# A hybrid transformer block on eight cores: the order of work in its first stage, and half of the first key block's product moved into it

**Profiler page.** The page is one execution under the profiler, slowest core; times in us unless marked ns, Lnnn a source line. Parts: engine busy times, 40 slices in busy tenths (PEclk is TensorE's granted clock), DMA queues, the critical chain, the costliest instruction groups (busy, mean ns, idle before and its releaser), DMA issues. The chain is left out here.

```text
span 932.8 us, 20059 instructions; the slowest of 8 cores (927.0 to 932.8 us)
## 1 busy us (share of the span) xinstructions
PE 845.3 (91%) x8518; PEld 670.1 (72%) x8518; DVE 589.2 (63%) x1141; ACT 453.1 (49%) x670; POOL 122.7 (13%) x53
## 2 busy tenths in 40 slices
PE   2699999999999999999999999969987785799987
PEld 2478879779779769769769769624655674499976
DVE  2615787677577577677678678424374475278876
ACT  5435463463454455355346246252233355277764
POOL 0322312212112111111211311000034000000000
PEclk9799999999999999999999999998988887778888
DMA  8322312212212113212212112494624861379993
GB/s 250 115 77 83 99 53 88 76 46 85 71 45 89 56 53 84 73 55 81 76 54 81 47 51 81 132 327 167 224 79 135 278 213 46 115 224 329 322 324 134
DMA packets 38088, 117.04 MB, mean 125 GB/s; under 512 B 4048, under 2 KB 5088, under 8 KB 38000
## 3 DMA queue, kind: packets, MB, share of 16 engines
q1 hardware_dynamic: 32224, 103.69, 34.4%
q10 hardware_dynamic: 5776, 12.07, 4.2%
HBM read 115.17 MB, written 5.82 MB: 130 GB/s over the span
## 5 line engine op out<-in xcount | busy, mean ns | idle before, releaser
L735 PE MATMUL banks<-act_hi,w_hi 128*128 128x512 f32 (+1 forms) x528 | 204.7, 388 | 7.3 <-PEq L342 6.8
L737 PE MATMUL banks<-act_hi,w_lo 128*128 128x512 f32 (+1 forms) x528 | 187.3, 355 | 0.0
L736 PE MATMUL banks<-act_lo,w_hi 128*128 128x512 f32 (+1 forms) x528 | 186.6, 353 | 0.0
L199 DVE TENSOR_TENSOR unit_lo<-ring,unit_hi 128x704 fp32r<-128x704 f32 (+1 forms) x114 | 121.2, 1073 | 39.6 <-ACT unit_hi L191 38.0
L191 ACT ACTIVATE unit_hi<-ring 128x704 fp32r<-128x704 f32 (+1 forms) x114 | 103.0, 908 | 60.9 <-PE banks L211 50.8
L676 POOL TENSOR_TENSOR w_lo<-w_raw,w_hi 128x1024 fp32r<-128x1024 f32 x31 | 74.6, 2405 | 428.6 <-ACT w_hi L1000 428.6
L735 PEld LDWEIGHTS banks<-act_hi,w_hi 128*128 128x128 f32 x528 | 99.7, 189 | 36.6 <-issue 16.0
L737 PEld LDWEIGHTS banks<-act_hi,w_lo 128*128 128x128 f32 x528 | 99.7, 189 | 12.0
L736 PEld LDWEIGHTS banks<-act_lo,w_hi 128*128 128x128 f32 x528 | 100.2, 190 | 9.9 <-issue 1.9
L1251 DVE SCALAR_TENSOR_TENSOR state<-banks,chunk_decay,chunk_add 128x64 f32<-128x64 f32 x112 | 31.6, 282 | 85.4 <-PE banks L772 85.4
L1373 DVE TENSOR_TENSOR lane_products<-a_lanes,inverse_lanes 128x126 f32<-128x126 f32 (+22 forms) x248 | 77.7, 313 | 5.4
(11 more groups left out here) (291 smaller groups left out, 1546.1 us busy)
## 6 DMA issues: line engine op xcount, KB each, us to landing
ring<-in_units SPq DMA_DIRECT2D x54, 512.0 KB, 7.1
w_raw<-in_wblocks SPq DMA_DIRECT2D x51, 512.0 KB, 3.8
ring<-in_ffn_units SPq DMA_DIRECT2D x64, 352.0 KB, 5.7
ring<-in_mix_units SPq DMA_DIRECT2D x14, 512.0 KB, 16.4
bias_scratch<-ext_scratch SPq DMA_DIRECT2D x8, 640.0 KB
bias<-bias_scratch ACTq DMA_DIRECT2D x8, 640.0 KB, 4.2
x_tok<-in_x_win SPq DMA_DIRECT2D x8, 512.0 KB, 11.0
b_ring<-in_mix_units SPq DMA_DIRECT2D x8, 512.0 KB, 19.9
```

What stands on the lines that cost most here:

```text
L199: e.nc.vector.tensor_tensor(e.u_wlo[:, k % SPLIT_RING, part], e.ring[:, u % RING, part], e.u_whi[:, k % SPLIT_RING, part].bitcast(F32), AL ...
L735: mm(to, whi[:, s, kt], e.hi[:, kt, cols], start=kt == 0, stop=False)
L736: mm(to, whi[:, s, kt], e.lo[:, kt, cols], start=False, stop=False)
L737: last = mm(to, wlo[:, s, kt], e.hi[:, kt, cols], start=False, stop=kt == KT - 1)
```

**Starting point.**

- median of 3 runs: 934.53 us (933.46 to 935.5)
- the profiled execution: 934.53 us
- its span, slowest core (5): 932.8 us
- spans of the cores: 927.0 to 932.8 us
- TensorE busy: 845.3 us, 91%
- VectorE / ScalarE / GpSimd busy: 63% / 49% / 13%
- first stage, core 5: up to 37.2 us

**Task.**

```
h = rms_norm(x, g_pre_mix)            # x * rsqrt(mean(x*x) + 1e-6) * gain
proj = h @ w_in                       # split into r, k, v, low-rank parts, q, k, v, gates
y_a = rwkv7_time_mix(...)             # token-shifted r, k, v; a recurrence over all tokens
y_b = chunk_attention(q, k, v, rel_bias)
x = x + rms_norm((sigmoid(z_ga) * (y_a @ w_branch_a) + sigmoid(z_gb) * (y_b @ w_branch_b)) @ w_out, g_post_mix)
```

**Patch.** In the first stage:

- SyncE loads weight block 0 ahead of x tiles 6 and 7; weight block 1 stays behind `rel_rev`.
- ScalarE does six squares, then the first four high parts of the first half, the high part of weight block 0, square 6, the other four high parts, square 7, the second root, two high parts of the second half, the high part of weight block 1 and the other six.
- VectorE does the eight low parts of the first half ahead of the extension rows and of the second half's scaling.
- The transposes use six banks in turn (0, 1, 2, 3, 5, 7) and wait for the low part six tiles back; bank 4 is kept for the product.
- TensorE multiplies key block 0 with the first 512 tokens into bank 4 (`first_keys`): four of the eight kt between the two halves, the other four after each second tile of the second half.

In the mixing phase `project` gets its list of spans from outside, and for k0 only the second one: 24 matmuls in place of 48. What is computed, and in which parts, stays the same.

```diff
--- before.py
+++ after.py
@@ -347,18 +347,19 @@
         x_in = [e.sem(f"x_in{i}") for i in range(NT)]
         par_in, rel_in, squared, ms_made, sd_made, rs_made, x_normed, transposed, hi_made, lo_made, ext_made = e.sem(
             "par_in", "rel_in", "squared", "ms_made", "sd_made", "rs_made", "x_normed", "transposed", "hi_made", "lo_made", "ext_made")
-        bank = lambda kt: e.ps[kt % 8]
+        free_banks = (0, 1, 2, 3, 5, 7)
+        bank = lambda g, kt: e.ps[free_banks[(g * KT + kt) % len(free_banks)]]
         cols = lambda g: slice(g * HALF, (g + 1) * HALF)
         block = ctx.enter_context(nc.Block())
 
         @block.sync
         def _(sp):
             for i in range(NT):
+                if i == 6:
+                    sp.dma_start(e.w_raw[:, 0], d["wblocks"][0]).then_inc(e.w_in[0], 16)
                 sp.dma_start(xb[:, i], d["x_win"][i * P:(i + 1) * P, :]).then_inc(x_in[i], 16)
             sp.dma_start(ext[:, 511:511 + REL], d["rel_rev"]).then_inc(rel_in, 16)
-
-            for b in range(SPLITS):
-                sp.dma_start(e.w_raw[:, b], d["wblocks"][b]).then_inc(e.w_in[b], 16)
+            sp.dma_start(e.w_raw[:, 1], d["wblocks"][1]).then_inc(e.w_in[1], 16)
 
             sp.wait_ge(ext_made, 2)
             sp.dma_start(e.ext_d, ext[:]).then_inc(e.ext_out, 16)
@@ -371,25 +372,41 @@
             nc.scalar.preload_act_table_set(SQRT_SET)
             act.dma_start(e.par[:], d["params"]).then_inc(par_in, 16)
             act.dma_start(e.consts[:], d["consts"]).then_inc(e.const_in, 16)
-            for g in range(2):
-                for i in range(4 * g, 4 * g + 4):
-
-                    act.wait_ge(x_in[i], 16)
-                    if i:
-                        act.wait_ge(squared, i)
-                    nc.scalar.activation(junk[:], xb[:, i], ACT.Square, accum_out=st[:, 0, i:i + 1]).then_inc(squared, 1)
+            def square(i):
+                act.wait_ge(x_in[i], 16)
+                if i:
+                    act.wait_ge(squared, i)
+                nc.scalar.activation(junk[:], xb[:, i], ACT.Square, accum_out=st[:, 0, i:i + 1]).then_inc(squared, 1)
+
+            def root(g):
                 act.wait_ge(ms_made, g + 1)
                 nc.scalar.activation(st[:, 1, 4 * g:4 * g + 4], st[:, 0, 4 * g:4 * g + 4], ACT.Sqrt).then_inc(sd_made, 1)
-            act.wait_ge(par_in, 16)
-            for g in range(2):
-                for kt in range(KT):
+
+            def high(g, kts):
+                for kt in kts:
                     act.wait_ge(transposed, g * KT + kt + 1)
                     gain = e.par[:, Q_PRE + kt:Q_PRE + kt + 1]
-                    nc.scalar.activation(e.hi[:, kt, cols(g)], bank(kt), ACT.Copy, scale=gain).then_inc(hi_made, 1)
-
-            for b in range(SPLITS):
+                    nc.scalar.activation(e.hi[:, kt, cols(g)], bank(g, kt), ACT.Copy, scale=gain).then_inc(hi_made, 1)
+
+            def high_of_block(b):
                 act.wait_ge(e.w_in[b], 16)
                 nc.scalar.activation(e.w_hi[:, b], e.w_raw[:, b], ACT.Copy).then_inc(e.w_high, 1)
+
+            for i in range(4):
+                square(i)
+            root(0)
+            square(4)
+            square(5)
+            act.wait_ge(par_in, 16)
+            high(0, range(4))
+            high_of_block(0)
+            square(6)
+            high(0, range(4, KT))
+            square(7)
+            root(1)
+            high(1, range(2))
+            high_of_block(1)
+            high(1, range(2, KT))
 
         @block.vector
         def _(vec):
@@ -402,17 +419,20 @@
                 for i in range(4 * g, 4 * g + 4):
                     nc.vector.tensor_scalar(xb[:, i], xb[:, i], st[:, 0, i:i + 1], None, ALU.mult).then_inc(x_normed, 1)
 
+            def low(g):
+                for kt in range(KT):
+                    vec.wait_ge(hi_made, g * KT + kt + 1)
+                    nc.vector.scalar_tensor_tensor(out=e.lo[:, kt, cols(g)], in0=bank(g, kt), scalar=e.par[:, Q_PRE + kt:Q_PRE + kt + 1],
+                                                   in1=e.hi[:, kt, cols(g)].bitcast(F32), op0=ALU.mult, op1=ALU.subtract).then_inc(lo_made, 1)
+
             scales(0)
+            vec.wait_ge(par_in, 16)
+            low(0)
             vec.wait_ge(rel_in, 16)
             nc.vector.tensor_copy(ext[:, 0:511], ext[:, 511:512].broadcast_to([2 * PAIRS, 511])).then_inc(ext_made, 1)
             nc.vector.memset(ext[:, 511 + REL:EXT], 0.0).then_inc(ext_made, 1)
             scales(1)
-            vec.wait_ge(par_in, 16)
-            for g in range(2):
-                for kt in range(KT):
-                    vec.wait_ge(hi_made, g * KT + kt + 1)
-                    nc.vector.scalar_tensor_tensor(out=e.lo[:, kt, cols(g)], in0=bank(kt), scalar=e.par[:, Q_PRE + kt:Q_PRE + kt + 1],
-                                                   in1=e.hi[:, kt, cols(g)].bitcast(F32), op0=ALU.mult, op1=ALU.subtract).then_inc(lo_made, 1)
+            low(1)
 
         @block.gpsimd
         def _(pool):
@@ -423,16 +443,32 @@
 
         @block.tensor
         def _(pe):
+            def transpose_rows(g, kt):
+                n = g * KT + kt
+                if n >= len(free_banks):
+                    pe.wait_ge(lo_made, n - len(free_banks) + 1)
+                for t in range(4):
+                    last = nc.tensor.transpose(bank(g, kt)[:, t * P:(t + 1) * P], xb[:, 4 * g + t, kt * P:(kt + 1) * P], e.ident)
+                last.then_inc(transposed, 1)
+
+            def first_keys(kt):
+                pe.wait_ge(lo_made, kt + 1)
+                nc.tensor.matmul(e.ps[4], e.w_hi[:, 0, kt], e.hi[:, kt, cols(0)], start=kt == 0, stop=False)
+                nc.tensor.matmul(e.ps[4], e.w_hi[:, 0, kt], e.lo[:, kt, cols(0)], start=False, stop=False)
+                nc.tensor.matmul(e.ps[4], e.w_lo[:, 0, kt], e.hi[:, kt, cols(0)], start=False, stop=kt == KT - 1)
+
             pe.wait_ge(e.const_in, 16)
-            for g in range(2):
-                pe.wait_ge(x_normed, 4 * g + 4)
-                for kt in range(KT):
-                    if g:
-
-                        pe.wait_ge(lo_made, kt + 1)
-                    for t in range(4):
-                        last = nc.tensor.transpose(bank(kt)[:, t * P:(t + 1) * P], xb[:, 4 * g + t, kt * P:(kt + 1) * P], e.ident)
-                    last.then_inc(transposed, 1)
+            pe.wait_ge(x_normed, 4)
+            for kt in range(KT):
+                transpose_rows(0, kt)
+            pe.wait_ge(e.w_low, 1)
+            for kt in range(4):
+                first_keys(kt)
+            pe.wait_ge(x_normed, 8)
+            for kt in range(KT):
+                transpose_rows(1, kt)
+                if kt % 2:
+                    first_keys(4 + kt // 2)
 
 
 
@@ -730,12 +766,12 @@
             if kts[0] == 0:
                 pe.wait_ge(w_lo, n + 1)
             for kt in kts:
-                for b, cols in enumerate(spans):
+                for b, cols in spans:
                     to = banks[b][:, 0:cols.stop - cols.start]
                     mm(to, whi[:, s, kt], e.hi[:, kt, cols], start=kt == 0, stop=False)
                     mm(to, whi[:, s, kt], e.lo[:, kt, cols], start=False, stop=False)
                     last = mm(to, wlo[:, s, kt], e.hi[:, kt, cols], start=False, stop=kt == KT - 1)
-                    if kt == KT - 1 and (len(places) > 1 or b == len(spans) - 1):
+                    if kt == KT - 1 and (len(places) > 1 or b == spans[-1][0]):
                         last.then_inc(filled[places[b] if len(places) > 1 else places[0]], 1)
 
         of_rows = [(c, j, h) for first in (0, 1) for c in range(NT) for j, h in ((0, first), (1, 1 - first))]
@@ -807,7 +843,10 @@
                 n = KT // PARTS[product]
                 spans = {"k": hs, "v": hs}
                 recent = [slice(SEQ - BAND, SEQ - BAND // 2), slice(SEQ - BAND // 2, SEQ)]
-                project(product, i, range(n * part, n * part + n), spans.get(product, recent))
+                spans = list(enumerate(spans.get(product, recent)))
+                if product == "k" and i == 0:
+                    spans = spans[1:]
+                project(product, i, range(n * part, n * part + n), spans)
...
@@ -816,7 +855,7 @@
                     last = mm(banks[0][:, tokens], w[:, kt], e.h_own[:, kt, tokens], start=kt == 0, stop=kt == KT - 1)
                 last.then_inc(done, 1)
             elif name == "l0":
-                project(name, i, range(KT), hs)
+                project(name, i, range(KT), list(enumerate(hs)))
             elif name in ("mT0", "mT1"):
                 pe.wait_ge(m_xn, 2)
                 for k in range(4):
```

**Forecast.** TensorE's matmul queue was taken as the bound from the mixing phase on. That phase starts 3.8 us later, at 41.0; plus 5.45, l0 comes at 46.45, not 50.86: 934.5 - 4.4 = 930.1 us, range 927.7 to 933.5.

**After the run.** The kernel needs nearly the same time, 0.46% less.

930.46 us (median of 6 runs, 929.18 to 931.3) in place of 934.88 (6 runs): ratio 0.9954, 95% interval 0.9941 to 0.9967, 4.4 us less. The profiled execution took 930.18 us for a span of 928.4.

The account below looks back on a forecast made before the run.

Parts of the forecast that it names:

- First transposes to square 7: First stage: ScalarE starts square 7 at 26.75, TensorE's transposes at 17.70; square 7 delayed by 6.8 us.
- Scaling to TensorE: First stage: 4.72 us from square 7 until TensorE has the second half, at 31.5 in place of 25.29.
- The first 12 key products: TensorE between the halves: run from 25.5 to 28.2, hidden in the wait for the scaling, even at 0.43 each.
- The slow stretch: TensorE from the second half's start: 4 us at the lower clock level, losing 2.0 us.
- Rival 1: No slow stretch in the second half, the clock bridging 3.3 us idle: 2.0 us more gained, 928.1 us; chance 0.15.
- Second half to the mixing phase: End of first stage: second half at TensorE at 31.5, mixing phase starts at 41.0, 3.8 us later than before.
- Fast entry: Head of mixing phase: TensorE starts at the upper clock level, 5.45 us to l0, saving 2.8 us of slow beginning.
- rival 2: Mixing phase starts slow all the same: costs 2.8 us, gain 1.6, 932.9 us; chance 0.15.
- The bias copy: ScalarE's load of the copied bias goes at 45.9, before its copy of k0 near 46.6: hidden by 0.7 us.
- the slack at v0: Mixing phase: v0's low parts are ready at 55.75, its start is 61.74, so 6.0 us cover the late bias copy.
- Sum at l0: First matmul of block l0 on core 5 at 46.45 in place of 50.86, 4.4 us less.
- Rival 3: Clock stays low from 31.5 through the second half into the mixing phase: 6.4 us more, 936.5 us; chance 0.06.

Follow-up runs that it names:

- after_again: The changed kernel, unaltered, run again on another chip: 0.9962 of the time of the kernel before.
- before_filled: The kernel before plus 52 unread identity transposes on TensorE between the last low parts and the mixing phase: 0.9983 of the kernel before.
- keys_outside: The changed kernel with all 48 products of key block 0 back in the mixing phase, new order kept: 1.0028 of the kernel before.
- scaling_clear: Changed kernel with squares 6, 7 as tiles arrive, second half scaled before low parts, GpSimd's weight block 0 low part after that scaling: 0.9915 of the kernel before.

**Why the prediction was right in its sum, and which steps were off.**

930.1 was forecast, 930.46 measured; the range held it, and a gain of 4.4 us was the sum on core 5. The same chain is read here on core 6, whose fourth tile arrived 2 us later than core 5's had; the steps are differences, so that shift drops out:

- *First transposes to square 7:* 9.05 forecast (17.70 to 26.75), 8.54 measured (19.71 to 28.25). **The delay of the second half was right**: TensorE had it at 33.10, 13.4 behind its first transposes; 13.8 forecast.
- *Scaling to TensorE:* 4.72 forecast from square 7, 4.85 measured.
- *The first 12 key products:* hidden, at the fast rate, as said; they end 2.5 us before the second half, where the forecast had 3.3. In after_again two cores did them at the slow rate, and they were hidden all the same.
- *The slow stretch:* 4 us and 2.0 lost forecast; 3 us at 0.52, so 1.5 lost. By the cores with and without it, 1.3 to 1.6 between the second half and the mixing phase. Rival 1 was true of core 2 alone in this execution and of five cores in after_again, so 0.15 was low; what decides it on a core stays open.
- *Second half to the mixing phase:* 9.5 forecast, 9.2 measured.
- *Fast entry, 5.45 to l0:* 5.6, rival 2 did not occur on any core: l0 follows the start of the phase by 5.5 to 5.6 on all eight. By before_filled the fast entry is worth 1.6 to 1.8 us of time, and 2.4 at l0 in the median of the cores, not the 2.8 of core 5 alone: a term of the sum that was too large.
- *The bias copy:* the step that said it hides by 0.7 us at ScalarE **missed** on four of the eight cores, where the wait held the copy of k0 by 0.1 to 1.6 us. On core 0, the worst, the product of k0 ended near 46.6 and its copy began at 48.22; on core 6 the product ended near 48.1 and the copy began at 48.71, and behind it the raw block held ScalarE by another 0.4 us up to 50.42. It cost nothing at TensorE for the reason given, the slack at v0: on core 6 low parts at 53.95, first matmul 58.76, 4.8 us in place of the 6.0 of before.
- *Sum at l0:* 4.4 on core 5 in the forecast; the cores' median moved by 3.7 (3.2 on core 5, whose own first transposes came 1.5 us later, at 19.20). That the time fell by 4.4 all the same lies within its interval (3.1 to 5.5); after_again gives 3.5 by its ratio (0.6 to 6.6) and 3.8 clean. The mechanism and its sizes to about a microsecond were right; that forecast and measured gain agree to a tenth is luck, since the fast entry was put too high on core 5's row.
- *Rival 3:* it did not occur in the changed kernel. In keys_outside, where the rest before the second half is 6.8 us or more, something near it does: slow into the transposes, up again behind them, and slow again in the mixing phase on six cores, slower than before by 2.6 us.

The sentence on the Trainium skill's rule (TensorE: Matmul & The Clock Gate, HAM oscillation) stands as the rows had it, agreeing in part: here the rest of 1.3 us ahead of 42.32 left the clock up, on the other cores too, and the 2.5 ahead of 33.10 brought 3 us at half speed on core 6 and none on core 2.

**What to carry to other kernels.**

A reordering that frees room for work on an idle engine has its own price: cost it alone, by the one instruction that moves back furthest (square 7, from 2.2 to 8.5 us behind the first transposes on core 5), before crediting the work that it makes room for. The moved product paid twice, by its own time and by keeping TensorE's clock up across the closing of a stage. And when a helper engine's instruction is moved, look at what runs beside it then: GpSimd's subtraction was free beside the low parts and cost 2.1 us beside the scaling.

**What the runs showed that was not expected.**

VectorE's scaling of four 128x1024 tiles takes 2.74 us alone and 4.83 to 4.85 beside a GpSimd subtraction of 2.35 us, while the subtraction itself keeps its time. The 16 low parts take 10.62 us both in the kernel before, where one subtraction and the start of another run beside the last of them, and in scaling_clear, where two run beside them whole. The Trainium skill, SBUF — State Buffer, section Who interferes with whom, has VectorE and GpSimd share one pair of ports under an exclusive lock, with `tensor_scalar` among the operations that may take it; one scaling of 2.84 us beside three of 0.75, begun 0.06 us behind the subtraction and ended 0.55 behind its end, agrees with a wait for the whole of the subtraction, not with a halved rate.

The start of a low stretch is not the same on all cores: in one execution of the changed kernel seven cores fell shortly before or within 0.6 us behind the start of the second half and one did not, with rests of the same 2.5 us; in the other, three of the six cores with that rest fell. Why the spans of the cores spread over 10 us late in the program (916.3 to 928.4 in the profile shown, with the early starters not always the fastest) was not tried.
